# One decoder layer on eight cores: the products of a core's own 64 tokens in plain fp32, in column halves, behind a ring of unsplit weight buffers

### Which function is being tuned?

```
x = x + 1/2 gt1 * (silu(h Wg1) * (h Wu1)) Wd1      h = rms(x)*g1*(1+sc1) + sh1     Wg1, Wu1: 1024 x 2816, Wd1: 2816 x 1024
x = x + gt2 * Mixer(rms(x)*g2*(1+sc2) + sh2)
x = x + 1/2 gt3 * (silu(h Wg2) * (h Wu2)) Wd2      h = rms(x)*g3*(1+sc3) + sh3
y = rms(x) * g4

Mixer(h): one projection h W_in gives q, k, v of 12 dilated heads (3 groups: every token, every 4th, every 16th),
          q, k, v and a forget logit of 8 FoX heads, and two gates ga, gb of width 1024
          ya = dilated window attention, groups merged by their softmax sums (256 wide);  yb = forgetting attention (512 wide)
          (sigmoid(ga) * (ya W_a) + sigmoid(gb) * (yb W_b)) W_o
```

### Which lines change?

All slots of own products lose their split. `own_pair` takes the place of `mm_own`, `down2` and `m_hl`: the stationary is the fp32 activation of 64 tokens, used twice, and the slot's two column blocks of 512 (or 128, 256) go to the two partition halves of one bank. Columns that belong together lie side by side in a slot: FoX and dilated queries, the two halves of a gate, gate and up of a chunk. One copy and one turn now serve 1024 columns, and ScalarE and VectorE read the turned bank 1 directly, with no sum of parts. Only ten slots behind the first block (`SPLIT_POST`) are still split, hi by ScalarE in two buffers in turn, lo by VectorE; `HI_AT` says behind which slot. POOL splits none, and starts its masks behind the last `h_ready`. The order of the slots, of the units of attention and of the loads is new; the loads of m = 0 and 1 are issued ahead of those of the last six slots of the first block. The ring has nine buffers up to m = 27 and then 22: `first_free` names each buffer's first slot. Everywhere the root is ScalarE's Abs_reciprocal_sqrt and a Newton step, without VectorE's reciprocal.

```diff
-M_FK, M_FVX, M_FQ, M_FVY, M_K0, M_QD, M_Q2, M_K12, M_V0, M_V12 = 0, 2, 3, 5, 8, 9, 13, 14, 18, 19
-M_GATES = (6, 11, 16, 21)
+M_FK, M_FVX, M_QF, M_FVY, M_K0, M_Q2, M_K12, M_V0, M_V12 = 0, 2, 3, 7, 10, 13, 14, 18, 21
+M_GA, M_GB = (8, 9, 11, 12), (16, 17, 19, 20)
...
+SPLIT_POST = (0, 1, 2, 7, 10, 14, 15, 18, 21, 22)
+HI_FREE_POST = {7: 0, 10: 2, 14: 7, 15: 10, 18: 14, 21: 15, 22: 18}
+HI_AT = {0: 7, 2: 10, 7: 14, 10: 15, 14: 18, 15: 21, 18: 22}
...
+SCORES_AT = {9: (0, 1), 12: (2, 3), 17: (4,), 18: (5,)}
+BIAS_AT = {9: (0, 1), 12: (2, 3), 17: (4,), 19: (5,)}
+EXP_AT = {9: (0, 1), 12: (2, 3), 17: (4,), 18: (5,)}
+TURNS_AT = {12: (0, 1), 17: (2, 3), 19: (4,), 21: (5,)}
+VALUES_AT = {13: (0, 1), 18: (2, 3), 23: (4, 5)}
+Y_AT = {18: 0, 23: 1}
+TURN_AT = {13: U_GA, 15: U_Q2, 16: U_K12, 21: U_GB, M_BRA: U_BRB, M_GU2 - 1: U_OUT, N_POST - 1: U_DOWN}
+TURN_AT.update({GU_END[i] + 1: U_GU + i for i in range(6)})
...
+        raw_all = raw_f + raw_x + [raw_w] + whi_f + [raw_v, hi_b] + raw_h + [hi_a] + x_halves + raw_a
+        first_free = {0: (3, (slot_used, 2 * GU_IT)), 1: (4, (slot_used, 2 * GU_IT)), 2: (5, (slot_used, N_FFN1)),
+                      3: (1, (slot_used, N_FFN1 - 2)), 4: (2, (slot_used, N_FFN1 - 1)), 5: (8, (slot_used, N_FFN1 - 1)),
+                      6: (0, (slot_used, N_FFN1)), 7: (6, (slot_used, N_FFN1)), 10: (7, (slot_used, N_FFN1 + 2)),
+                      28: (9, (pv_done, 4)), 32: (10, (slot_used, N_FFN1 + M_V12 + 1))}
+        first_free.update({34 + i_: (11 + i_, (slot_used, N_FFN1 + M_V12 + 2)) for i_ in range(5)})
+        first_free.update({39 + i_: (16 + i_, (pv_done, 6)) for i_ in range(6)})
...
+            for n in range(2, 28):
                 load(n)
+            load(slot(M_FK))
+            load(slot(M_FK + 1))
+            for n in range(28, N_FFN1):
+                load(n)
+            for m in (3, 4, 5, 2):
+                load(slot(m))
...
-            lo(POOL_LO[0])
             n_step = [0]
-            pool.wait_ge(slot_used, N_FFN1)
+            pool.wait_ge(h_ready, 3 * KC)
...
-                act.activation(dst, var, ACT.Sqrt).then_inc(std_ready, 1)
+                act.activation(dst, var, ACT.Abs_reciprocal_sqrt).then_inc(root_ready, 1)
...
-            lo(N_FFN1)
+            lo(slot(M_FK + 1))
             tail_variance(0)
...
-                dve.wait_ge(std_ready, r + 1)
-                if r:
-                    step(dve.reciprocal(root, std))
-                else:
-                    root = std
+                dve.wait_ge(root_ready, r + 1)
                 step(dve.tensor_tensor(work, root, root, ALU.mult))
...
-            def mm_own(out_, a, b, first, last):
-
-                pe.matmul(out_, a, b[0], start=first, stop=False)
-                return pe.matmul(out_, a, b[1], start=False, stop=last)
+            def own_pair(bank, act_, weights, width, first, last):
+
+                pe.matmul(banks[bank][0:E_, 0:width], act_, weights[:, 0:width], start=first, stop=last)
+                return pe.matmul(banks[bank][E_:P, 0:width], act_, weights[:, width:2 * width], start=first, stop=last)
...
+                for kk in range(parts):
+                    k = j * parts + kk
+                    last = own_pair(2 + i % 2, own_h[:, k, :], raw_of(n)[:, kk * 2 * width:(kk + 1) * 2 * width], width, k == 0, k == KC - 1)
                 return last.then_inc(slot_used, 1)
...
-                pe.wait_ge(*(split(slot(m)) if m < M_DOWN2 else landed(slot(m))))
+                pe.wait_ge(*(split(slot(m)) if m in SPLIT_POST else landed(slot(m))))
```

More of the change, by code:

```diff
@@ L154, in build @@
         post = ExitStack()
-        raw_x = [twice(f"rawx{s}", [P, WIDE], where=post) for s in range(3)]
+        raw_x = [twice(f"rawx{s}", [P, SLOT], where=post) for s in range(2)]
+        hi_a = twice("hia", [P, SLOT], where=post)
         mixed = ExitStack()
@@ L167, in build @@
         raw_v = twice("rawv", [P, SLOT], where=post)
-        whi_x = [sb(f"whix{s}", [P, WIDE], F32R, where=post) for s in range(2)]
         attention = ExitStack()
@@ L361, in _ @@
             sp.dma_start(fbias[:, :], fb_in).then_inc(const_landed, 16)
-            for n in range(N_FFN1 + 3, N_SLOTS):
-                load(n)
+            for m in range(6, N_POST):
+                load(slot(m))
             for h in range(2):
@@ L1094, in _ @@
-                if m not in FIRST_AFTER:
-                    after(m)
-            residual(18, 2)
-            own_norm(3, tmpA[:, 0, :])
+                if m == M_BRA:
+                    merge_fox()
+                    merge_dilated()
+                if m == M_GU2 - 1:
+                    residual(U_OUT, 1)
+                    own_norm(2, own_h[:, :, :])
+                    for h in range(2):
+                        x_ = own_h[:, 4 * h:4 * h + 4, :]
+                        step(own_factor(x_))
+                        dve.tensor_tensor(x_, x_, per_four(mod[:, 6 * KC:7 * KC], h), ALU.add).then_inc(x2_ready, 1)
@@ L1098, in _ @@
+                if m - 1 in GU_END:
+                    hid2_product(GU_END.index(m - 1))
+            for m in range(N_POST):
+                after(m)
+            residual(U_DOWN, 2)
+            own_norm(3, tmpA[:, 0, :].rearrange("p (k t) -> p k t", k=KC))
             for h in range(2):
-                own_factor(tmpA[:, 0, :], h).then_inc(y_out, 1)
+                own_factor(four(tmpA[:, 0, :], h)).then_inc(y_out, 1)
         @block.tensor
@@ L1382, in products @@
+                    for kk in range(2):
+                        k = k_first + kk
+                        last = own_pair(bank, src[:, k, :], raw_of(n)[:, kk * D:(kk + 1) * D], T,
+                                        k == (2 if m < M_BRA else 0), k == k_end - 1)
                     return last.then_inc(slot_used, 1)
                 i, j = divmod(m - M_GU2, 4)
-                width = CHUNKS[i][0]
-                if width == 256:
-                    which, parts, second = j, KC, 0
-                else:
-                    which, second, parts = j // 2, j % 2, 4
@@ L1410, in after @@
                     last.then_inc(cum_sum, 1)
-                if m in TURN_UNIT_AT:
-                    unit = TURN_UNIT_AT[m]
-                    turn(1, unit, GW if unit == 4 else T)
+                if m in TURN_AT:
+                    turn(TURN_AT[m])
                 for u in VALUES_AT.get(m, ()):
```

600 lines of the change are left out of this document (218 added, 382 removed).

### Where does the old version spend its time?

How to read it: one execution, slowest core, us unless ns; L and a number is a source line. 1 busy time by engine, 2 the same in 40 slices (tenths; PEclk the granted TensorE clock), 3 DMA queues, 4 the chain that set the end, 5 groups by cost and what they waited for, 6 DMA issues and landing times.

```text
span 718.5 us, 7375 instructions; the slowest of 8 cores (713.5 to 718.5 us)
## 1 busy us (share of the span) xinstructions
PE 614.2 (85%) x2980; PEld 493.7 (69%) x2980; DVE 456.6 (64%) x513; ACT 268.5 (37%) x281; POOL 185.7 (26%) x120
## 2 busy tenths in 40 slices
PE   1048999999999999999999968799988984767795
PEld 0036788888888888888888967798776863555652
DVE  2898465365554555546441379946687598899924
ACT  4515332323223232213122222635476665555411
POOL 0590011010110101111100039942272214365400
PEclk9998999999999999999999999999999987698897
DMA  8972484655646456475542714134599499999800
GB/s 231 319 248 59 135 254 144 229 164 188 201 157 228 165 187 210 175 225 183 200 142 110 223 45 155 59 135 164 207 317 339 157 307 336 345 338 312 296 24 15
DMA packets 26433, 142.42 MB, mean 198 GB/s; under 512 B 3088, under 2 KB 3472, under 8 KB 14496
## 3 DMA queue, kind: packets, MB, share of 16 engines
q1 hardware_dynamic: 18336, 112.60, 48.1%
q0 software_dynamic: 8064, 29.36, 11.5%
HBM read 141.69 MB, written 0.26 MB: 198 GB/s over the span
## 4 chain that ended last, share of the span: by engine, by line
PE 68%; DVE 20%; DMA 5%; issue 3%; ACT 2%; SPq 1%; DVEq 0%; ACTq 0%
PE bank L1105 19%; PE bank L1106 19%; PE bank L1107 19%; DMA pro_w<-in_ada_t 3%; PE bank L1279 3%; PE bank L1111 3%; PE bank L1112 2%; DMA raw<-in_w_stream 2%; DVE tmpA L706 2%; DVE whi L670 2%; DVE h L713 1%; DVE pro_w L718 1%; DVE xT_lo L673 1%; DVE rawx_lo L673 1%; DVE raw_lo L673 1%
## 5 line engine op out<-in xcount | busy, mean ns | idle before, releaser
L1105 PE MATMUL bank<-h,whi 128*128 128x512 f32 (+1 forms) x416 | 163.3, 393 | 42.7 <-DVE h L713 42.3
L673 DVE TENSOR_TENSOR raw_lo<-raw,whi 128x2048 fp32r<-128x2048 f32 (+1 forms) x40 | 92.5, 2313 | 159.0 <-ACT whi L444 158.9
L1106 PE MATMUL bank<-h,whi 128*128 128x512 f32 (+1 forms) x416 | 161.2, 387 | 0.0
L1107 PE MATMUL bank<-h,raw_lo 128*128 128x512 f32 x352 | 141.5, 402 | 0.0
L444 ACT ACTIVATE whi<-raw 128x2048 fp32r<-128x2048 f32 (+1 forms) x44 | 82.5, 1876 | 157.9 <-DMA raw<-in_w_stream 157.2
L1105 PEld LDWEIGHTS bank<-h,whi 128*128 128x128 f32 x416 | 81.2, 195 | 64.8 <-issue 27.5
L389 POOL DMA_DIRECT2D ada_ring<-in_ada_t x56 | 29.8, 532 | 274.5 <-DVE ada_ring L718 274.5
L1106 PEld LDWEIGHTS bank<-h,whi 128*128 128x128 f32 x416 | 81.3, 195 | 16.2
L1107 PEld LDWEIGHTS bank<-h,raw_lo 128*128 128x128 f32 x352 | 67.7, 192 | 16.6
L1105 PE MATMUL bank<-hid,whi 128*128 128x512 f32 (+1 forms) x220 | 76.7, 349 | 0.0
L1106 PE MATMUL bank<-hid,whi 128*128 128x512 f32 (+1 forms) x220 | 76.6, 348 | 0.0
(11 more groups left out here) (264 smaller groups left out, 1085.8 us busy)
## 6 DMA issues: line engine op xcount, KB each, us to landing
raw<-in_w_stream SPq DMA_DIRECT2D x48, 1024.0 KB, 7.6
ada_ring<-in_ada_t POOLq DMA_DIRECT2D x56, 512.0 KB, 6.8
rawx<-in_w_stream SPq DMA_DIRECT2D x19, 1024.0 KB, 8.8
pro_w<-in_ada_t SPq DMA_DIRECT2D x8, 1024.0 KB, 23.8
xT<-in_w_stream SPq DMA_DIRECT2D x6, 1024.0 KB, 10.5
rawh<-in_w_stream SPq DMA_DIRECT2D x6, 1024.0 KB, 9.1
rawa<-in_w_stream SPq DMA_DIRECT2D x6, 1024.0 KB, 15.2
rawfox<-in_w_stream SPq DMA_DIRECT2D x4, 1024.0 KB, 12.0
```

The costliest lines, as they stand in the source:

```text
L673: dve.tensor_tensor(lo_of(n), raw_of(n), hi_of(n).bitcast(F32), ALU.subtract).then_inc(split_done, 1)
L1105: pe.matmul(out_, a[0], b[0], start=first, stop=False)
L1106: pe.matmul(out_, a[0], b[1], start=False, stop=False)
L1107: return pe.matmul(out_, a[1], b[0], start=False, stop=last)
```

### How fast was the old version?

| | us |
|---|---|
| median of 3 runs | 721.47 |
| the profiled execution | 720.44 |
| its span on the slowest core (core 1) | 718.5 |
| TensorE busy | 614.2 (85%) |
| VectorE busy | 456.6 (64%) |
| ScalarE busy | 268.5 (37%) |
| POOL busy | 185.7 (26%) |
| data moved | 142.42 MB, mean 198 GB/s |

### Did it help?

The edit saved 6.3% of the run time.

The changed kernel takes 676.49 us (median of 4 runs, 675.67 to 676.85) where the kernel before, on the same chip, takes 721.0; the ratio of the means is 0.9372, 95% interval 0.9339 to 0.9406. The forecast was 673, with a range of 661 to 693. The profiled execution took 676.85 us; its eight spans lie between 670.0 and 675.1, and the page is that of core 2.

What follows compares the result with a forecast made beforehand. It took VectorE's splits, DMA close behind, to bound the second feed-forward block. Load 28 at 549 + 107.8 + 2 = 659, last product 661, tail 10: span 671, plus 1.9, so 673 us; range 661 to 693.

Steps and rivals of the forecast that it cites:

- Bound of the stage: Gate and up of the second feed-forward block: VectorE's splits set the end before, DMA close behind; afterwards the transfers do.
- Side by side pairs, 1.72 us a slot: Own slots' two column halves run together on TensorE: 1.72 us a slot against 1.88 before, 42 slots.
- Rival (c): Pairs sharing a stationary and bank don't run side by side: 3.43 us an own slot, 753 us in all; chance 0.04.
- Changes of mode, 4 us: TensorE switching between pairs and full-width products: about 0.25 us each, 15 up to slot 23, put at 4 us, ends 0 and 8.
- The attention part, 109.9 us: From the keys' end to slot 23: 111.4 us before, 109.9 after, as waits go out and changes and ScalarE waits come in.
- rival (b): Attention waits more with ScalarE's and VectorE's queues reordered: 8 us for four waits, 20 for ten, 681 to 693; chance 0.14.
- Hand-off, 14 us shorter: Between first feed-forward block and mixer: keys end at 452.5 instead of 466.7, 14 us earlier; bounds 0 and 19.
- rival (a): The passage from first feed-forward block into the mixer keeps its length, something unseen holding h2 back: 687 us; chance 0.13.
- Start of load 28, 549: In the weight ring, this load waits for the values of FoX unit 3, which end at 549, 12.6 us ahead of slot 23.
- Transfers, 35 x 3.08 us: Slots 28 to 62 stream through a never-empty queue at 340 GB/s: 107.8 us, the last landing at 659.
- Last product 661, tail 10, span 671: Kernel's end: TensorE's last product at 661, 1.7 us behind the last landing, then 10 us instead of 11.5, span 671.
- Rival (d), the clock: Waits in the last stage lower TensorE's clock: 3 us (676) for the last eight slots, or 720 if low from slot 30; long form 0.03.

### Why the time came out as predicted, and where the steps did not

**Bound of the stage** (splits before, transfers after): right. That the transfers set the end now, two kernels show from either side. That the splits did before is read from the waits in the earlier trace rows and from VectorE's 67.6 of 71 us, 2.1 of 47 us in 593:640 now; no run takes the splits away alone.

**Side by side pairs, 1.72 us a slot**: right at full clock. Rival (c) is out.

**Changes of mode, 4 us**: mis-sized. The changed kernel's trace has them at every border; this is one, on core 2:

```profile
462.10 0.28 PE L983 MATMUL bank<-hib_lo,h 128*128 128x264 f32 x1
462.31 0.64 PE L987 MATMUL bank<-raw,own_h 128*64 128x512 f32 x1
```

The full-width products ahead of it start 0.12 us apart, the first pair 0.21 us behind the last of them, and the second pair 0.48 instead of 0.43 us behind the first: 0.14 us for a change into pairs. Out of pairs it is 0.09 us (485.70 to 486.22, where the next pair would start at 486.13). For eight changes in and eight out up to slot 23 that makes an estimate of 1.8 us.

**The attention part, 109.9 us**: 107.1 came, from the keys' end to slot 23. But 3.35 + 1.6 us of it is a wait and a low clock that were not in the sum, so what was in the sum was too high by some 8 us. The changes of mode are 2.2 us of that, the waits for ScalarE 1.6 (2.1 and 0.7 priced; one of 1.19 us at 511.94 found); some 4 us are open. That the two errors nearly cancel is luck. Of rival (b) one wait came.

**Hand-off, 14 us shorter**: 16.1 came, and rival (a) is out, but the working behind it is partly wrong. That POOL's subtraction held VectorE's step is right, and the run that put it back paid 4.8 us. "The change takes POOL's subtraction away ... so this loses 3.84 us" names the wrong edit: with the subtraction left on POOL nothing is lost, since ScalarE's earlier copy had moved it. The reciprocals were priced at 1.75 twice in the same sum; put back, they moved the keys' end by 0.6 us. And the lengthened norm steps, 2.7 us a half beside the masks, are no loss of TensorE's in the new kernel: the expectation for that run priced them at 7 us, and it measured 0.9, not told from zero. In the kernel before part of those steps' length came from ScalarE too: its copies L444 of 1.96 and 1.90 us stand between its norm steps at 450.12 and 454.59, and the last h waits 0.66 us for it. The parts undone singly add to some 6 us of the 16 at the keys' end (5.2, 0.6 and 0.1); the rest I could not assign to one edit, as each hides under TensorE's products once another is gone.

What it was for TensorE can be said better. The table of the kernel before, core 1 (PE busy, clock, DMA share, GB/s):

```profile
425.10:431.00 5.90, 0.05 (x1) 0.72 0.51 134
431.00:435.00 4.00, 4.00 (x18) 0.56 0.96 295
435.00:459.00 24.00, 17.61 (x125) 0.99 0.19 68
459.00:463.00 4.00, 4.00 (x25) 0.65 0.41 129
```

and of the changed kernel, core 2:

```profile
425.10:431.00 5.90, 4.37 (x31) 1.00 0.88 277
```

Before, TensorE stood idle for 12.2 us of this stretch, and twice went on behind its waits at a granted clock of 0.56 and 0.65, which cost it another 3.2 us ((1 - 0.56) x 4 + (1 - 0.65) x 4). Now it is idle for 1.5 us and the clock stays at 1.00 up to 450.6. That is 13.9 of the 16.1 us. The prediction's sum allowed 1 us for one turn of the clock in the changed kernel, which did not come.

**Start of load 28, 549**: 545.1 on core 2, 547.1 on core 0, 544.9 in the mean of the eight. Earlier by the hand-off's 2 us and the attention's 3.

**Transfers, 35 x 3.08 us**: mis-sized. On core 0 the last slot starts at 662.3, 115.2 us behind that issue; the sum had 107.8 and 2 us of landing, so 5.4 us are missing. The table of core 0 (PE busy, clock, DMA share, GB/s) shows where:

```profile
540.00:547.50 7.50, 7.50 (x63) 1.00 0.00 0
547.50:563.00 15.50, 15.50 (x82) 1.00 0.99 309
563.00:640.00 77.00, 66.53 (x328) 0.96 1.00 340
640.00:660.00 20.00, 11.77 (x50) 1.00 0.98 337
```

First, the count. The sum takes load 27 for done when load 28 is issued. It waits for a buffer as well, and is issued at 545.34, 1.8 us ahead of load 28 at 547.12, into a queue that moved nothing since 540. So 36 loads, 37.75 MB, stand in the last stretch, and the table adds to 37.7. That is 1.3 us (36 x 3.08 from 545.34 against 35 x 3.08 from 547.12). Second, the rate: 309 GB/s in the first 15.5 us and 340 or 337 behind, 1.6 us in all against 340 throughout. Loads 28 to 33 were issued one by one there as buffers came free (547.12, 550.31, 552.98, 555.94, 556.31, 559.81), but the DMA share was 0.99, so "from there on the queue never runs empty" is not refuted by it, and why the full queue moved less is open. Third, the ends: the first bytes move 2.2 us behind the issue, and the last slot starts 2.3 us behind 660.0, by when all but 0.1 MB had moved, some 4.4 us where the sum had 2.

**Last product 661, tail 10, span 671**: on core 0 the last product ends at 664.2, 9.5 us ahead of the span's end at 673.7; on core 2 at 665.0, 10.1 ahead of 675.1. On core 0 the 3 us late are the transfers' 5.4 less the earlier start. So the time fell 3.5 us from the forecast partly by luck: the start of load 28 was too late in the sum, and the transfers behind it too short.

**Rival (d), the clock**: neither of its forms. The waits of 0.5 to 1.9 us ahead of the down slots left the clock at 1.00 on core 0. Instead two cores had 0.81 for the whole stage, core 2 without a wait in it before 653, and it cost nothing while the transfers were behind TensorE; with an earlier transfer it cost 4 us. So "11 us to spare" holds for six cores of eight; core 2, at 0.81, has 2.3.

**Also missed**: the hole. I wrote that up to slot 27 the ring is full, which is right in that every buffer is taken, and did not ask what the queue does while TensorE holds them all: in 530:545 the changed kernel moves 80 GB/s on core 2. Filling it with one dead region was worth 2.8 us, and the last six buffers of the deep ring nothing.

### What carries over to other kernels?

Once the transfers set the end, the time is the start of the last unbroken stretch plus its bytes: look for the hole ahead of it, and for a region that is dead there, before adding buffers at the end. A wait of TensorE is to be priced with the low clock behind it, here 3.35 us of wait and 1.6 us of slow pairs, and its cause sought in what stands ahead of the needed instruction in its queue. In counting what is left for the queue behind a hole, begin with the first load that comes behind it, here 27 and not 28. Where a small VectorE step is oddly long, see what GpSimd runs beside it, and then which engine's order decides when that starts; undoing one edit alone can return nothing if another one moved the collision.

### What was not expected of the hardware?

- A granted clock of 0.81, between the two levels, on some cores only and for the whole of a stage of dense plain column pairs (593:665 on cores 2 and 3, while cores 0 and 1 of the same die had 1.00 and 0.99): pairs start 0.525 us apart throughout, against 0.43 on core 0 with the same instructions. In other runs it was on other cores or on none. No run here shows what grants it.
- A VectorE product of 0.42 us lasted 4.68 us when it started 0.41 us behind a GpSimd subtraction of 128x2048, while the same product with GpSimd through took 0.42 or 0.43. A reciprocal of the same size, with one input, kept its 1.75 us inside such a subtraction.
